# A decoder block on one core: two loads issued by another engine, search operands and dots in PSUM, a halved conditioning stage and an end taken block by block

### What is the reference?

```python
# D_MODEL 1024, SEQ 512, PEER_HEADS 8, PEER_NKEYS 128, PEER_TOPK 16, float32
ada = silu(c) @ w_ada + b_ada
sh1, sc1, g1, sh2, sc2, g2 = jnp.split(ada[:, None, :], 6, axis=-1)
h = rms_norm(x, norm_mix_gain) * (1.0 + sc1) + sh1
x = x + g1 * hybrid_mixer(h, positions, w_in, ...)      # retention with rotary(positions), convolution
h = rms_norm(x, norm_ffn_gain) * (1.0 + sc2) + sh2
# peer_ffn, per block of 128 tokens
v1, i1 = lax.top_k(s1, 16); v2, i2 = lax.top_k(s2, 16)  # s1, s2: (tokens, 8 heads, 128 keys)
cand_s = v1[..., :, None] + v2[..., None, :]            # 256 candidates of a head
top_s, pos = lax.top_k(cand_s, 16)
eidx = take_along_axis(i1[..., :, None] * 128 + i2[..., None, :], pos)
act = gelu(einsum('thkd,td->thk', expert_u[eidx], h))
y = einsum('thk,thkd->td', softmax(top_s) * act, expert_v[eidx])
x = x + g2 * y
return rms_norm(x, final_norm_gain)
```

### Which lines change?

ACT no longer issues the loads of `pos_i` and of the first `row`; SyncE (SP) issues them, between weight loads. The partition sum of `ada_acc1` becomes two jobs, each with the shift and scale columns of four feature groups, and DVE makes `h` of the first four before it waits for the second job. In `topk`, from head 2 on, the second key's values and the float copies of indices and picks lie in PSUM bank 0; the dots lie in PSUM bank 3. At the end the order of blocks is 0, 1, 2, ND, each with its own variance, root, scaling and store.

```diff
+        in_bank = [ps[:, 0, i * NC // 4:(i + 1) * NC // 4].rearrange("p (a b k) -> p a b k", a=2, b=NB) for i in range(3)]
+        dots_kept = ps[:, 3, 0:NPAIR]
...
@@ sync
             for u in range(1, SLOTS):
                 weight_unit(u)
+            sp.dma_start(pos_i, positions[0].rearrange("(b p) -> p b", p=P),
+                         allow_slow_non_contiguous=True).then_inc(pos_in, 16)
...
                 weight_unit(u)
+                if u == 2 * CH["v", 1]:
+                    sp.dma_start(row, ret_gn_gain[0].partition_broadcast(P)).then_inc(row_in, 16)
@@ scalar
-            act.dma_start(pos_i, positions[0].rearrange("(b p) -> p b", p=P),
-                          allow_slow_non_contiguous=True).then_inc(pos_in, 16)
-            act.dma_start(row, ret_gn_gain[0].partition_broadcast(P)).then_inc(row_in, 16)
             act.wait_ge(x_loaded, 16)
...
-            act.activation(dots, dots, ACT.Gelu_apprx_tanh).then_inc(dots_gelu, 1)
+            act.activation(dots, dots_kept, ACT.Gelu_apprx_tanh).then_inc(dots_gelu, 1)
...
-            for n, b in enumerate([ND] + list(range(ND))):
+            for n, b in enumerate(list(range(ND)) + [ND]):
                 act.wait_ge(x1_ready, D // NC * NB + n + 1)
                 act.activation(squares_out[:, b], x1[:, b], ACT.Square, accum_out=n_s[:, b:b + 1]).then_inc(sumsq, 1)
-            square_root(3 + RET_HEADS + NB, n_s[:, 0:NB], n_v[:, 0:NB])
+                square_root(3 + RET_HEADS + NB + n, n_s[:, b:b + 1], n_v[:, b:b + 1])
@@ tensor
-            job_may_start(pe, "ada_cols", 0)
-            for m in range(2 * KD):
-                mm = pe.matmul(job_bank("ada_cols", 0)[:, m:m + 1], ada_acc1[:, m * P:(m + 1) * P], ones[:, 0:1],
-                               start=True, stop=True)
-            mm.then_inc(job_ready, 1)
+            for n in range(2):
+                job_may_start(pe, "ada_cols", n)
+                for kind in range(2):
+                    for k in range(HU):
+                        m = kind * KD + n * HU + k
+                        mm = pe.matmul(job_bank("ada_cols", n)[:, kind * HU + k:kind * HU + k + 1],
+                                       ada_acc1[:, m * P:(m + 1) * P], ones[:, 0:1], start=True, stop=True)
+                mm.then_inc(job_ready, 1)
@@ vector: the shift and scale columns and h, now for n in 0, 1 with own = four feature groups
+            for n in range(2):
+                own = slice(n * HU, (n + 1) * HU)
+                job_is_ready(dve, "ada_cols", n)
...
+                for k in range(n * HU, (n + 1) * HU):
+                    dve.tensor_scalar(xT[:, k], xT[:, k], sc_col[:, k:k + 1], sh_col[:, k:k + 1],
+                                      ALU.mult, ALU.add).then_inc(h_full, 1)
+                    if k:
+                        h_low_part(k - 1)
@@ vector: topk
+                if h < 2:
+                    val_2, idx_f, pick_f = vals[:, 1], idx_in_row, pick_in_row
+                else:
+                    val_2, idx_f, pick_f = in_bank[0][:, 1], in_bank[1], in_bank[2]
+                best = (vals[:, 0], val_2)
...
-                each(lambda a, b: st.inc(dve.max(vals[:, a, b, 0:8], found_in(a, b))))
+                each(lambda a, b: st.inc(dve.max(best[a][:, b, 0:8], found_in(a, b))))
...
@@ vector: row_dots
-                st.do(dve.tensor_copy(dots[:, bass.ds(r * NG, slots)], dots_now[:, 0:slots]))
+                st.do(dve.tensor_copy(dots_kept[:, bass.ds(r * NG, slots)], dots_now[:, 0:slots]))
@@ vector: the end
+            def add_experts(n, b): ...            # the two products and the addition of before
+            def last_variance(n, b):
+                one = slice(b, b + 1)
+                dve.wait_ge(sumsq, 2 * NB + n + 1)
+                dve.tensor_scalar(n_v[:, one], n_s[:, one], 1.0 / D, EPS, ALU.mult, ALU.add).then_inc(var_ready, 1)
+                dve.wait_ge(var_ready, FIRST_ROOT + n)
+            def write_block(n, b):
+                one = slice(b, b + 1)
+                root_reciprocal(FIRST_ROOT + n, n_v[:, one], n_s[:, one], n_y[:, one], n_t[:, one])
+                dve.scalar_tensor_tensor(out=out_buf[:, b], in0=x1[:, b], scalar=n_y[:, one], in1=row,
+                                         op0=ALU.mult, op1=ALU.mult).then_inc(out_ready, 1)
+            dve.wait_ge(tile_used, 2 * TILES)
+            dve.wait_ge(row_in, 48)
+            order = list(range(ND)) + [ND]
+            add_experts(0, order[0])
+            for n in range(1, NB):
+                add_experts(n, order[n])
+                last_variance(n - 1, order[n - 1])
+                write_block(n - 1, order[n - 1])
+            last_variance(NB - 1, order[-1])
+            write_block(NB - 1, order[-1])
```

More of the change, by code:

```diff
@@ L247, in block_program @@
         idx_u = place("idx_u", [P, 2, NB, TOPK], U32)
-        idx_f = place("idx_f", [P, 2, NB, TOPK])
+        idx_in_row = place("idx_in_row", [P, 2, NB, TOPK])
         top = place("top", [P, NB, TOPK])
@@ L251, in block_program @@
         pick_u = place("pick_u", [P, 2, NB, TOPK], U32)
-        pick_f = place("pick_f", [P, 2, NB, TOPK])
+        pick_in_row = place("pick_in_row", [P, 2, NB, TOPK])
         found = place("found", [P, 2, NB, TOPK])
@@ L309, in block_program @@
         out_ready, out_written = sem("out_ready"), sem("out_written")
-        jobs = [("cols", 0), ("cols", 1), ("sub", 0)] + [("xT", i) for i in range(2 * NB)] + [("ada_cols", 0)]
+        jobs = [("cols", 0), ("cols", 1), ("sub", 0)] + [("xT", i) for i in range(2 * NB)] + [("ada_cols", i) for i in range(2)]
         JOB_BANK = {job: n % 4 for n, job in enumerate(jobs)}
@@ L1144, in _ @@
                 job_is_read(dve, "cols", i)
[L1145 to L1151, removed]
             for n in range(2 * NB):
@@ L1157, in h_low_part @@
                 dve.tensor_tensor(hT_lo[:, k], xT[:, k], hT_hi[:, k].bitcast(F32), ALU.subtract).then_inc(h_low, 1)
[L1159 to L1163, removed]
+            for n in range(2):
+                own = slice(n * HU, (n + 1) * HU)
+                job_is_ready(dve, "ada_cols", n)
+                bank = job_bank("ada_cols", n)
+                st.inc(dve.tensor_tensor(sh_col[:, own], bank[:, 0:HU], colsT[:, own, TAPS + 4], ALU.add))
+                st.do(dve.tensor_tensor(sc_col[:, own], bank[:, HU:2 * HU], colsT[:, own, TAPS + 5], ALU.add))
+                dve.scalar_tensor_tensor(out=sc_col[:, own], in0=sc_col[:, own], scalar=1.0, in1=colsT[:, own, TAPS + 3],
+                                         op0=ALU.add, op1=ALU.mult).then_inc(job_freed("ada_cols", n), 1)
+                job_is_read(dve, "ada_cols", n)
+                for k in range(n * HU, (n + 1) * HU):
[3 more added lines that the diff above has]
+                        h_low_part(k - 1)
             h_low_part(KD - 1)
@@ L1384, in found_in @@
                     return scores[:, h * 2 + a, b * NKEYS:(b + 1) * NKEYS]
-                each(lambda a, b: st.inc(dve.max(vals[:, a, b, 0:8], found_in(a, b))))
+                each(lambda a, b: st.inc(dve.max(best[a][:, b, 0:8], found_in(a, b))))
                 st.wait_apart()
-                each(lambda a, b: st.inc(dve.max_index(idx_u[:, a, b, 0:8], vals[:, a, b, 0:8], found_in(a, b))))
-                each(lambda a, b: st.inc(dve.match_replace(work[:, a, b], vals[:, a, b, 0:8], found_in(a, b), VERY_LOW)))
+                each(lambda a, b: st.inc(dve.max_index(idx_u[:, a, b, 0:8], best[a][:, b, 0:8], found_in(a, b))))
+                each(lambda a, b: st.inc(dve.match_replace(work[:, a, b], best[a][:, b, 0:8], found_in(a, b), VERY_LOW)))
                 st.wait_apart()
-                each(lambda a, b: st.inc(dve.max(vals[:, a, b, 8:16], work[:, a, b])))
+                each(lambda a, b: st.inc(dve.max(best[a][:, b, 8:16], work[:, a, b])))
                 st.wait_apart()
-                each(lambda a, b: st.inc(dve.max_index(idx_u[:, a, b, 8:16], vals[:, a, b, 8:16], work[:, a, b])))
+                each(lambda a, b: st.inc(dve.max_index(idx_u[:, a, b, 8:16], best[a][:, b, 8:16], work[:, a, b])))
                 st.inc(dve.tensor_tensor(cand.rearrange("p b (i j) -> p b i j", i=TOPK),
-                                         vals[:, 0].unsqueeze(3).broadcast_to(grid),
-                                         vals[:, 1].unsqueeze(2).broadcast_to(grid), ALU.add))
+                                         best[0].unsqueeze(3).broadcast_to(grid),
+                                         best[1].unsqueeze(2).broadcast_to(grid), ALU.add))
                 st.wait_apart()
@@ L1584, in _, with add_experts @@
             dve.wait_ge(g_free[NG + 1], U_USES[1] + TILES // RAW)
-            for n, b in enumerate([ND] + list(range(ND))):
-                if n == 1:
-                    dve.wait_ge(tile_used, 2 * TILES)
+            FIRST_ROOT = 3 + RET_HEADS + NB
+            def add_experts(n, b):
                 for half in range(D // NC):
@@ L1595, in _ @@
```

(11 more changed lines are left out.)

### Where does the old version spend its time?

One profiled execution on the slowest core, in us unless ns is written; L12 is line 12 of the kernel. 1 busy time (PEld: TensorE's weight loads), 2 busy tenths in 40 slices (PEclk: granted clock), 3 DMA queues, 4 the chain that ended last, 5 costly groups with the idle time before them and its releaser, 6 DMA issues.

```text
span 1861.3 us, 27620 instructions
## 1 busy us (share of the span) xinstructions
PE 1736.5 (93%) x8723; PEld 1531.0 (82%) x8723; DVE 1467.7 (79%) x2464; ACT 641.7 (34%) x879; POOL 923.5 (50%) x555
## 2 busy tenths in 40 slices
PE   1899999989869999999899999999899999999995
PEld 1787888768758899998899999999788888888884
DVE  4679999547653958999979999971688888888887
ACT  3323222352232243332244444433333333333332
POOL 1343444542222267777666666675344444454441
PEclk9799999989979999999899999999999999999998
DMA  8572223211312257877678999997999999999994
GB/s 326 209 288 91 90 92 112 68 46 58 127 53 77 94 192 250 272 243 234 220 255 278 339 342 337 346 344 279 319 350 354 359 346 358 350 358 348 358 355 150
DMA packets 314624, 449.93 MB, mean 242 GB/s; under 512 B 16296, under 2 KB 229544, under 8 KB 313549
## 3 DMA queue, kind: packets, MB, share of 16 engines
q1 hardware_dynamic: 275888, 310.95, 48.8%
q0 software_dynamic: 36864, 134.23, 21.0%
q10 hardware_dynamic: 1822, 4.14, 0.6%
HBM read 396.83 MB, written 52.43 MB: 241 GB/s over the span
## 4 chain that ended last, share of the span: by engine, by line
PE 46%; DVE 12%; issue 2%; DMA 1%; POOL 1%; ACT 0%; DVEq 0%; SPq 0%; ACTq 0%; POOLq 0%
PE ps L877 14%; PE ps L878 14%; PE ps L879 14%; PE ps L1049 5%; DVE gathered L1443 1%; DVE onehot L1428 1%; DVE onehot L1422 1%; DMA tile_raw<-in_peer_uT 1%; DVE pairs L1431 1%; DVE idx_u L1393 1%; DVE idx_u L1388 1%; DVE work L1389 1%; DVE pos_u L1411 0%; POOL tile_lo L520 0%; DVE pos_u L1403 0%
## 5 line engine op out<-in xcount | busy, mean ns | idle before, releaser
L794 ACT ACTIVATE tile_hi<-tile_raw 128x1024 fp32r<-128x1024 f32 x256 | 271.3, 1060 | 729.5 <-PE ps L879 716.9
L520 POOL TENSOR_TENSOR tile_lo<-tile_raw,tile_hi 128x1024 fp32r<-128x1024 f32 x128 | 313.3, 2448 | 189.6 <-ACT tile_hi L794 189.3
L492 POOL TENSOR_TENSOR w_lo<-w_raw,w_hi 128x2048 fp32r<-128x2048 f32 x44 | 205.7, 4675 | 393.5 <-ACT w_hi L629 393.5
L877 PE MATMUL ps<-hT_hi,tile_hi 128*128 128x384 f32 x1024 | 351.0, 343 | 20.5 <-POOL tile_lo L520 17.9
L527 POOL DMA_INDIRECT gathered<-in_peer_v,expert_v x128 | 220.6, 1723 | 280.7 <-DVE ps L1555 244.4
L878 PE MATMUL ps<-hT_lo,tile_hi 128*128 128x384 f32 x1024 | 344.3, 336 | 0.0
L879 PE MATMUL ps<-hT_hi,tile_lo 128*128 128x384 f32 x1024 | 344.2, 336 | 0.0
L877 PE MATMUL ps<-tile_hi,wt_hi 128*128 128x512 f32 x768 | 299.6, 390 | 6.0 <-DVE wt_lo L1536 6.0
L878 PE MATMUL ps<-tile_lo,wt_hi 128*128 128x512 f32 x768 | 299.5, 390 | 0.0
L879 PE MATMUL ps<-tile_hi,wt_lo 128*128 128x512 f32 x768 | 299.4, 390 | 0.0
L877 PEld LDWEIGHTS ps<-hT_hi,tile_hi 128*128 128x128 f32 x1024 | 193.9, 189 | 28.2 <-issue 19.8
(11 more groups left out here) (207 smaller groups left out, 2851.3 us busy)
## 6 DMA issues: line engine op xcount, KB each, us to landing
tile_raw<-in_peer_uT SPq DMA_DIRECT2D x128, 512.0 KB, 5.2
tile_raw<-in_peer_v SPq DMA_DIRECT2D x128, 512.0 KB, 7.4
w_raw<-in_w_in SPq DMA_DIRECT2D x28, 1024.0 KB, 5.1
acts_dram<-acts SPq DMA_DIRECT2D x128, 192.0 KB, 3.8
routes_dram<-stage SPq DMA_DIRECT2D x48, 512.0 KB, 7.1
acts_in<-acts_dram SPq DMA_DIRECT2D x128, 192.0 KB, 7.0
routes_in<-routes_dram SPq DMA_DIRECT2D x64, 384.0 KB, 7.2
ada_q<-in_w_ada SPq DMA_DIRECT2D x32, 512.0 KB, 7.9
```

Of the source, the lines that this page charges most:

```text
L492: pool.tensor_tensor(w_lo[:, u % SLOTS], w_raw[:, u % SLOTS], w_hi[:, u % SLOTS].bitcast(F32), ALU.subtract).then_inc(w_low, 1)
L520: pool.tensor_tensor(by_k(tile_lo[:, raw % 2]), tile_raw[raw], by_k(tile_hi[:, raw % 2].bitcast(F32)), ALU.subtract).then_inc(tile_low, 1)
L794: act.activation(by_k(tile_hi[:, raw % 2]), tile_raw[raw], ACT.Copy).then_inc(tile_high, 1)
L877: pe.matmul(dst, sh, mh, start=start, stop=False)
```

### How long did it take before?

| what | value |
|---|---|
| median of the runs | 1861.66 us |
| the profiled execution's own time | 1863.16 us |
| its span | 1861.3 us |
| PE busy | 1736.5 us, 93% of the span |
| DVE busy | 1467.7 us, 79% |
| POOL busy | 923.5 us, 50% |
| PE busy in 100 to 300 us | 200.0 us, granted clock 1.00 |
| PE busy in 650 to 900 us (five stretches of 50 us) | 48.74, 47.66, 47.81, 49.09, 46.17 us, clock 1.00 |
| PE busy in 900 to 950 us | 43.26 us, clock 0.90 |
| PE's waits on POOL's `tile_lo` in 560 to 960 us | 14.7 us in 16, the longest 6.3 |
| PE busy in 1350 to 1800 us | 450.0 us, clock 1.00 |
| landing of `x_in` after its issue at 0.76 us | 12.2 us |
| first `w_lo` on POOL | begins at 43.67 us, takes 5.32 us |
| first product of `h` on PE | begins at 61.08 us |
| granted clock of PE in 51 to 66 us | 0.50 |

### What happened to the run time?

The kernel now needs 1.6% less time.

The changed kernel takes 1833.22 us (median of 4 runs, 1832.47 to 1833.95) against 1862.55 us before (median of 4 runs; the 1861.66 us given above is that of three of them): a ratio of 0.9836, 95% interval 0.9816 to 0.9856. Its profiled execution spans 1831.4 us, 29.9 less than that of before.

| stretch of the span (us) | before | after | difference |
|---|---|---|---|
| start to the first product of `h` on PE | 61.08 | 50.16 | -10.9 |
| to ACT's first high part of an expert tile | 592.2 | 592.7 | +0.5 |
| to PE's turning of the pairs (the search) | 295.4 | 275.1 | -20.3 |
| to the start of PE's last product | 890.3 | 889.3 | -1.0 |
| to the end | 22.3 | 24.1 | +1.8 |

A forecast was written before the change was run, and what follows sets the result against it. PE was taken as busy nearly throughout, so a gain must remove its waits at start, search and end. Sum: 1861.7 - 11 - 9 + 2 = 1843.7 us; predicted 1844 us, range 1834 to 1855.

The forecast's parts named there:

- The start: Before the first product of `h`: loads leave ACT, so PE's first product comes at about 50 us instead of 61.08; 11 us less.
- The halved sum job: At the start, the conditioning sum split in two: said to lie mostly behind POOL's low part of the first weights.
- The search: DVE's expert heads: 3 us less each for six, plus 5 for dots' copies, less 4; PE gets 9 us back.
- the clock dip: PE's slower clock in 650 to 950 us, beside some 17 us lost there; 9 us expected back of both.
- The costs charged against the search: In the expert heads: 4 us for slower small PSUM accesses and stalls that move to operations still in SBUF.
- The end: Last blocks: 5.3 us of DVE steps each, four times 21.2, less some saved by a lone last store; 2 us lost.
- The rival that did not come: SP stalls 6.5 and 13.9 us, PE waits 20 us for weights, search gains nothing: about 1873 us; slower given 0.03.

### Why the prediction had the direction and the start right, and the search too small

The change is faster, 1833.2 against 1862.6 us, mainly because DVE's search of the expert heads no longer stands behind POOL. With the search edits alone (small operands and dots in PSUM) the kernel took 1841.8 us, and the stretch from the first expert tile to the turning of the pairs took 275.1 us against 295.4: the same 20.3 us that the changed kernel's trace is shorter there, of 29.9 us in all. Moving the two loads from ACT to SP alone gave 1851.9 us, about 11 us less. The forecast was 17.7 us, and 29.3 came.

**The start: right, 11 us forecast, 10.9 measured.** The prediction said that the conditioning sums would reach PE near 38 us, that PE would be at its transposes until 41 us, and that the high and low parts of the first weights would then hold the first product until about 50 us instead of 61.08. The sums came a little later, at 41.84 us, since the last of their loads let DVE go on only at 39.4 us, and the product at 50.16. The halved sum job was said to lie mostly behind the low part; with the loads moved and the job left whole the product came at 50.22 us, so it is worth nothing in this place. DVE's scale column, 128x4 numbers, began at 44.19 us while POOL's low part ran and ended with it, 3.86 us later.

**The search: the mechanism right, the term mis-sized, 9 us forecast, 20.3 measured.** This is the step that failed. The prediction said that DVE's one-hot products share time with POOL's SBUF work, that operations with one PSUM operand don't, and that DVE would save 3 us for each of six heads plus 5 us of the dots' copies, less 4 us of costs. That is 19 us of DVE time, and of it only 9 were passed on to PE, without a row that says so. The traces say otherwise. From the first head found to the last DVE took 295.1 us before (621.7 to 916.8) and 273.4 after (611.3 to 884.7), 21.7 less. POOL waits for a head before it gathers, makes PE's low parts (the second part of each number of an expert tile) in the same program order, and PE waits for those: POOL's waits for heads fell from 14.8 to 0.2 us, PE's waits for low parts from 14.7 to 2.1. The chain of waits of the kernel before had run over DVE's instructions alone from 722 to 916 us, and a saving on such a chain arrives in full until the next limit. That limit is PE itself: over the search stretch, with 1565 recorded products in both traces, it is idle for 17.25 us before and for 3.15 in the changed kernel. That is 14.1 of the 20.3 us. Of the other 6.2 the clock took about 2.9: behind the last head PE stood still from about 914 to 920.2 us and then ran at its lower level, and 19 products took 6.22 us where at full clock they take 3.3 (0.173 us each). The last 3.3 us lie in PE's busy time and were not traced further. The prediction had named the clock dip beside the idle time, and still expected only 9 us of the two.

**The costs charged against the search were too high.** Of DVE's own time, the products gave 15.2 us where 18 were forecast, and the dots' copies 8.6 where 5 were. (The prediction had put an undisturbed product at 1.18 us, half of a pair's 2.36; by itself one takes 1.21 to 1.22.) Against this the prediction set four microseconds for slower accesses to PSUM and for stalls that move. Searches that read their eight values from PSUM take 286 ns against 284 to 286; the one-hot products take 1218 ns against 1222; the casts that write to PSUM take 284 and 294 ns against 216 and 226, 68 ns more, twelve times. The stalls that moved are real, and they were forecast in kind: the subtraction that writes `pairs`, all in SBUF, went from 5.8 to 12.0 us. That alone is more than the four. But the integer shift after the casts went from 8.1 to 3.6, the candidate sums and the casts took 1.9 less each, and in all DVE is busy for some 26 us less in this stretch, so that the net cost was none.

**What shows the mechanism.** In the kernel before, two products of 1.2 us each took 6.64 us, each ending 1.1 us after a POOL operation had ended (789.26 and 792.60 us). In the changed kernel two of the same line run from 845.03 us in 2.35 us, beginning inside a POOL operation. With only the picks in PSUM, an operand of the comparison and not of the multiplication, the comparison took at most 1.222 us everywhere, and the multiplication next to it, untouched, up to 2.94 us. The Trainium skill, page "SBUF — State Buffer", section "Who interferes with whom", says that a DVE instruction with two SBUF inputs contends with a GpSimd instruction that reads SBUF, that the shared ports are an exclusive lock, and that one with at most one SBUF input outside the two-port modes doesn't contend. The traces agree for the products, and for the reductions of the one-hot tensor, which have one SBUF input and took 1206 to 1223 ns throughout. The copies of the dots, one input but SBUF on both sides, were held up to 3.1 us until their destination lay in PSUM; in which mode they ran no run shows. The Trainium skill, page "VectorE: DVE Perf Modes", in the section on the TRN2 errata, has 120 fixed cycles for a PSUM source against 58 for an SBUF source; for these products, which read one operand of each kind, the measurement shows no such difference, and the measurement decides.

**The end: right, 2 us lost forecast, 1.8 measured.** It was said that each block now pays for its own variance, root and reciprocal, and that this costs more than the earlier stores save. From PE's last product to the end the changed kernel takes 24.1 us, the one before 22.3. DVE's steps there took 20.55 us against 18.6, where 21.2 had been reckoned, and the last store saved 0.2 us. The changed kernel with the old end took 1831.2 us and 22.3 us there.

**The rival that did not come.** The way to slower was that SP would stall on the two issues as ACT had and starve PE of weights. SP did spend 4.84 us on the positions, but three weight loads were ahead of it. The row, which had held ACT for 13.87 us, was issued at 191.08 us in 0.51, and PE is busy for 249.0 of the 249 us from 51 to 300 us.

What stays open, beside the last 3.3 us of PE's busy time, is how much a single stall depends on the way two engines happen to meet. With the picks alone in PSUM the stretch fell by 14.6 us in one execution, more than the moved operand can account for; untouched copies stalled less too (4.2 us against 10.8).

### What carries over to other kernels?

Where DVE and POOL work side by side, look at the spread of one DVE shape, not at its mean: a 1.22 us operation that sometimes takes 3.4 may be waiting for a POOL operation (compare when the two end), and here moving one small operand of it to PSUM took the wait away without touching POOL. If the chain of waits runs over that engine without a break, pass the whole saving on until the next engine is full, and count the clock that a wait costs the matmul engine (some 2.9 us here). Taking a final reduction block by block pays only if something overlaps it: here DVE was at work almost throughout, and with four small chains in place of one the end took 1.8 us longer.

### What did the runs show of the hardware that was not expected?

The issue of a load can hold its engine for long: on ACT the positions took 6.54 us and a broadcast row 13.87 us to issue while about 400 GB/s were in flight, and ACT's arithmetic waited behind them in program order, though its data had landed at 13 us. Only what stood ahead of the issue in the program still ran during it (an activation at 7.00 us). It is not the load alone that decides: on SP, later in the kernel, the same row took 0.51 us to issue. Which condition makes the difference was not tried.

One more wait differs between traces without an edit that touches it. PE waits 7.5 us for a copy of `qT` by ACT in the traces of the kernels before and after, but 0.9 us in those of the kernel with only `topk`'s operands in PSUM and of the one with only the picks there, and in these two the expert tiles begin at 644.0 and 644.6 us instead of 652.5 to 653.6, though PE's first product starts within 0.6 us of the same time. The profiled execution of the former (1834.49 us) lies 11.6 us below its median, and some 9 of these lie ahead of the search; therefore the search stretches and not the spans were compared. Its seven runs fall into two groups, two at 1834.49 and 1835.00 and five at 1845.07 to 1847.68, so the difference comes and goes within one kernel. What decides it was not tried.

The same kernel before took 1853.21 to 1868.08 us in 20 runs, the changed one 1832.47 to 1833.95 in its 4. That the stalls against POOL made the difference is not shown: the kernel with only `topk`'s operands in PSUM, without most of them, still ranged from 1834.49 to 1847.68 in 7.
